# Memory keys, values and one projection computed beside 32 streamed experts

### What is the reference?

```python
x = x + routed_experts(rmsnorm(x, g_ffn), ...)            # 32 experts, top 4, 12.6 MB of weights each
hp = rmsnorm(x, g_ple)
x = x + sigmoid(hp @ w_ple_gate) * (p @ w_ple_proj)       # (256,1024)@(1024,1024), (256,256)@(256,1024)
x = x + 0.5 * swiglu(rmsnorm(x, ffn1_norm), ffn1_w_gu, ffn1_w_down)
x = x + mixers(rmsnorm(x, mix_norm)) @ w_out
m = rmsnorm(mem, mem_kv_norm)                             # mem: 256 x 1024, an input
k, v = split(m @ mem_w_kv, 2)                             # (256,1024)@(1024,2048)
x = x + attention(rmsnorm(x, mem_q_norm) @ mem_w_q, k, v) @ mem_w_o
x = x + 0.5 * swiglu(rmsnorm(x, ffn2_norm), ...)
```

### What was edited?

The ring's order changes: the memory's key and value weights become eight parts of 1 MB, one behind the gate and up parts of each of experts 11 to 18, and the projection's become four parts of 0.26 MB at experts 28 to 31. `beside(n)` computes on them between the two halves of the down product of expert n - 1, into the bank that the gather uses. At experts 6, 7, 9 and 10 the memory is transposed there, one half of it loaded before the experts and the other among them, and at expert 26 `p`. The check for crowded experts stands in front of the sixth expert's gate and up. The ple gate is computed on the raw `x` (times the gain), and the norm's factor is applied as the scale of the sigmoid. The last expert's results are handed over bank by bank (`combine_last`). Moved functions (`spilled`) are left out below.

```diff
@@ Plan: the order of the ring
         for e in range(NE + 1):
             if e < NE:
                 add(("gate_up", e), [("w_gate_up", 2 * k, 2, 0, 2048) for k in range(4)], e, False)
+            if e in MEM_KV:
+                add(("beside", e), [("mem_w_kv_2", 0, 8, (e - MEM_KV[0]) * 256, 256)])
+            if e in PLE_PROJ:
+                add(("beside", e), [("w_ple_proj", 0, 2, (e - PLE_PROJ[0]) * 256, 256)])
             if e:
                 add(("down", e - 1), [("w_down", 4 * k, 4, 0, 1024) for k in range(2)], e - 1, False)
-        for b in range(2):
-            add(("ple_proj", b), [("w_ple_proj", 0, 2, b * 512, 512)])
         for b in range(2):
             add(("ple_gate", b), [("w_ple_gate", 4 * i, 4, b * 512, 512) for i in range(2)])
-        for c in range(4):
-            add(("mem_k", c), [("mem_w_kv_2", 0, 8, c * 256, 256)])
         self.ffn("ffn1")
-        for b in range(2):
-            add(("mem_v", b), [("mem_w_kv_2", 4 * i, 4, 1024 + b * 512, 512) for i in range(2)])
@@ TensorE
+            def tok_both(lT, i, bank, key):
...
+                for h in range(2):
+                    hs, o = slice(h * 128, (h + 1) * 128), PS[:, bank, h * 256:(h + 1) * 256]
+                    for k in range(nk):
+                        e.matmul(o, lT[0][:, k, hs], whi[:, k, :], start=k == 0, stop=False, skip_group_check=True)
+                        e.matmul(o, lT[0][:, k, hs], wlo[:, k, :], start=False, stop=False, skip_group_check=True)
+                        t = e.matmul(o, lT[1][:, k, hs], whi[:, k, :], start=False, stop=k == nk - 1, skip_group_check=True)
+            def beside(n):
...
+                if n in MEM_T:
...
+                        t = e.transpose(PS[:, BM, c * 128:(c + 1) * 128], mem[:, k * 128:(k + 1) * 128], ident)
+                elif n in MEM_KV:
...
+                    (feat if n < MEM_KV[4] else tok_both)(mT, of["beside", n][0], BM, ("beside", n))
+                elif n == P_T:
...
+                else:
...
+                    tok_both(pT, of["beside", n][0], BM, ("beside", n))
             def down(n):
                 for kp in range(2):
+                    if kp:
+                        beside(n + 1)
@@ TensorE, the loop over experts
+                if n == CHECK:
+                    crowded()
                 gate_up(n)
...
+                    if n in MEM_T + (P_T,):
+                        e.wait_ge(*dve["beside", n])
+                    elif n in MEM_KV:
+                        e.wait_ge(*act["beside", n])
                     gather(g + 1, i, BM)
...
-            e.wait_ge(p_in, 16)
-            turn_pair(p_raw, 0, 2, BM, "p_t")
             e.wait_ge(*act["HT", NE - 1])
             down(NE - 1)
-            combine(NE - 1)
+            combine_last()
@@ ScalarE, the ple stage
-                e.activation(normed[:, h, :], x[:, h, :], ACT.Square,
-                             accum_out=ss_of["after"][:, h:h + 1]).then_inc(*act.now(("sq_after", h)))
-                root("after", h, ss_of["after"])
...
+            for nb in range(2):
+                for h in range(2):
+                    squares("after", h, nb, W(2048, 2, D))
+            e.wait_ge(*dve["ms_after"])
+            e.activation(rp, rp, ACT.Sqrt).then_inc(*act.now("root_after"))
...
-                    e.activation(sgate[:, h, b * 512:(b + 1) * 512], PS[:, 2 * b + h, :],
-                                 ACT.Sigmoid).then_inc(*act.now(("ple", b, h)))
+                    e.activation(PS[:, 2 * b + h, :], PS[:, 2 * b + h, :], ACT.Sigmoid,
+                                 scale=rp[:, h:h + 1]).then_inc(*act.now(("ple", b, h)))
@@ ScalarE and VectorE, each expert
+                if n in MEM_KV + PLE_PROJ:
+                    hi_to(of["beside", n][0])
...
+                if n in MEM_KV + PLE_PROJ:
+                    lo_to(of["beside", n][0])
                 e.wait_ge(*pe["gu", n])
```

More of the change, by code:

```diff
@@ L87 @@
 SLOT = 4096
+CHECK = 5
+MEM_T = (6, 7, 9, 10)
+MEM_KV = tuple(range(11, 19))
+P_T, PLE_PROJ = 26, (28, 29, 30, 31)
 class Plan:
@@ L156, in on_vector @@
     def on_vector(self, i):
-        return i < 10 or 23 <= i < 26 or (self.parts[i].name[:3] in ("ffn", "mem") and i % 2 == 0)
+        name = self.parts[i].name
+        if name in ("mem_w_kv_2", "w_ple_proj"):
+            return True
+        if name == "w_ple_gate":
+            return i - self.of["ple_gate", 0][0] in (1, 3)
+        return i < 10 or 23 <= i < 26 or (name[:3] in ("ffn", "mem") and i % 2 == 0)
 class Count:
@@ L345, in build @@
         table_out = stats(1)
-        SUMS = {n: stats(4) for n in ("out", "ple", "mix", "mem", "ffn2", "final")}
+        SUMS = {n: stats(4) for n in ("out", "after", "ple", "mix", "mem", "ffn2", "final")}
         ss_of = {n: stats(2) for n in ("out", "after", "mem_s", "ffn1", "mix", "mem", "ffn2", "final")}
@@ L750, in gate_up @@
                     t.then_inc(*pe.now(("w", w), *([("gu", n)] if kp == 3 else [])))
+            def beside(n):
+                if n not in MEM_T + MEM_KV + (P_T,) + PLE_PROJ:
+                    return
+                e.wait_ge(*dve["XG", (n - 1) // 4 + 1, (n - 1) % 4] if n <= PLE_PROJ[0] else act["beside", n - 1])
+                if n in MEM_T:
+                    j = MEM_T.index(n)
+                    e.wait_ge(*dve["mem_n", j // 2])
+                    for c in range(4):
+                        k = 4 * (j % 2) + c
+                        t = e.transpose(PS[:, BM, c * 128:(c + 1) * 128], mem[:, k * 128:(k + 1) * 128], ident)
+                    t.then_inc(*pe.now(("beside", n)))
+                elif n in MEM_KV:
+                    if n == MEM_KV[0]:
+                        e.wait_ge(*dve["beside", MEM_T[3]])
+                    (feat if n < MEM_KV[4] else tok_both)(mT, of["beside", n][0], BM, ("beside", n))
+                elif n == P_T:
+                    e.wait_ge(p_in, 16)
+                    turn_pair(p_raw, 0, 2, BM, ("beside", n))
+                else:
+                    if n == PLE_PROJ[0]:
+                        e.wait_ge(*dve["beside", P_T])
+                    tok_both(pT, of["beside", n][0], BM, ("beside", n))
             def down(n):
                 for kp in range(2):
+                    if kp:
+                        beside(n + 1)
                     w = of["down", n][kp]
@@ L769, in combine, with combine_last @@
                             t = e.matmul(PS[:, BY + 2 * h + dh, :], PW[n % 2][p0:p0 + 64, h * 128:(h + 1) * 128],
-                                         half[p0:p0 + 64, :], start=False, stop=n == NE - 1, skip_group_check=True)
+                                         half[p0:p0 + 64, :], start=False, stop=False, skip_group_check=True)
                 t.then_inc(*pe.now(("comb", n)))
+            def combine_last():
+                n = NE - 1
+                e.wait_ge(*dve["YR", n])
+                for dh in range(2):
+                    for h in range(2):
+                        p0 = dh * 64
+                        for half in (YRh, YRl):
+                            t = e.matmul(PS[:, BY + 2 * h + dh, :], PW[n % 2][p0:p0 + 64, h * 128:(h + 1) * 128],
+                                         half[p0:p0 + 64, :], start=False, stop=half is YRl, skip_group_check=True)
+                        t.then_inc(*pe.now(("y", h, dh)))
@@ new lines, in spilled @@
+            def spilled(n):
+                e.wait_ge(o_go["pe"], 1)
+                e.sem_clear(o_go["pe"])
+                e.wait_ge(o_bias, 16)
+                e.transpose(PS[:, 5, 0:16], obr, ident[0:16, 0:16]).then_inc(o_pe, 1)
+                for j in range(8):
+                    e.wait_ge(o_dma[j % 2], 32 * (j // 2 + 1))
+                    e.wait_ge(o_v, 2 + 5 * j)
+                    for i in range(2):
+                        for k in range(8):
+                            m = e.matmul(PS[:, 4, i * 256:(i + 1) * 256], ob[j % 2][:, i, k, :], hT32[:, k, :],
+                                         start=k == 0, stop=k == 7)
+                    m.then_inc(o_pe, 1)
+                e.wait_ge(o_v, 2 + 5 * 8)
+                for j in range(4):
+                    e.wait_ge(o_dma[j % 2], 128 + 16 * (j // 2 + 1))
+                    for kk in range(2):
+                        for h in range(2):
+                            for nb in range(2):
+                                m = e.matmul(PS[:, 4 + 2 * h + nb, :], oh[:, 2 * j + kk, h * 128:(h + 1) * 128],
+                                             ob2[j % 2][:, kk, nb * 512:(nb + 1) * 512],
+                                             start=(j == 0 and kk == 0), stop=(j == 3 and kk == 1))
+                    m.then_inc(o_pe, 1)
@@ new lines, in crowded @@
+            def crowded():
+                e.wait_ge(*act["PW", CHECK])
+                e.wait_ge(*act["HT", CHECK - 1])
+                e.wait_ge(*dve["cs", CHECK])
+                e.wait_ge(*dve["counts"])
+                most = e.value_load(cnt[0:1, 32:33], min_val=0, max_val=S)
+                with e.If(most > CAP):
```

(193 more changed lines are left out.)

186 lines of the change are left out of this document (33 added, 153 removed).

### What does the profiler show before the change?

One profiled execution on the slowest core, in us unless ns is written; L12 is line 12 of the kernel. 1 busy time (PEld: TensorE's weight loads), 2 busy tenths in 40 slices (PEclk: granted clock), 3 DMA queues, 4 the chain that ended last, 5 costly groups with the idle time before them and its releaser, 6 DMA issues.

```text
span 1916.5 us, 21028 instructions
## 1 busy us (share of the span) xinstructions
PE 1678.5 (88%) x9327; PEld 1081.6 (56%) x9328; DVE 585.1 (31%) x722; ACT 541.6 (28%) x714; POOL 365.0 (19%) x112
## 2 busy tenths in 40 slices
PE   8988899888888888888888878899998888789997
PEld 6776533323233233232332225899988867779996
DVE  4776411111111111111111013533323854433322
ACT  6564300000000000000000006544445455444441
POOL 0433000000000000000000005333437332214441
PEclk9999999999999999999999998999999888989999
DMA  7426799999999999999999995455545223325552
GB/s 237 159 89 219 264 383 428 427 428 427 427 428 428 427 427 429 427 428 428 426 428 428 427 424 192 144 186 176 196 167 186 67 88 105 127 88 183 189 179 86
DMA packets 123133, 546.45 MB, mean 285 GB/s; under 512 B 5440, under 2 KB 68032, under 8 KB 98368
## 3 DMA queue, kind: packets, MB, share of 16 engines
q1 hardware_dynamic: 121696, 540.43, 71.1%
q0 software_dynamic: 1056, 4.05, 0.8%
q10 hardware_dynamic: 288, 0.59, 0.1%
HBM read 544.00 MB, written 1.05 MB: 284 GB/s over the span
## 4 chain that ended last, share of the span: by engine, by line
PE 58%; DMA 29%; DVE 8%; ACT 4%; issue 1%; POOL 0%; ACTq 0%; DVEq 0%
DMA ring<-in_w_down 28%; PE PS L746 8%; PE PS L758 7%; PE PS L895 6%; PE PS L510 6%; PE PS L511 6%; PE PS L512 6%; PE PS L479 2%; PE PS L480 2%; PE PS L481 2%; PE PS L705 2%; PE PS L769 2%; ACT ring L1107 1%; PE PS L730 1%; PE PS L465 1%; DVE work L2047 1%
## 5 line engine op out<-in xcount | busy, mean ns | idle before, releaser
L746 PE MATMUL PS<-ring,work 128*64 128x512 f32 x2048 | 461.4, 599 | 55.2 <-DMA ring<-in_w_gate_up 55.2
L2188 POOL TENSOR_TENSOR ring<-ring,ring 128x2048 fp32r<-128x2048 f32 (+1 forms) x76 | 347.3, 4580 | 756.1 <-ACT ring L1107 756.0
L746 PEld LDWEIGHTS PS<-ring,work 128*64 128x64 f32 x2048 | 140.3, 137 | 357.0 <-issue 237.5
L758 PE MATMUL PS<-ring,work 128*64 128x512 f32 x1024 | 234.8, 601 | 72.9 <-DMA ring<-in_w_down 42.2
L1107 ACT CAST ring<-ring 128x2048 fp32r<-128x2048 f32 (+1 forms) x130 | 243.3, 1886 | 74.7 <-DMA ring<-in_ffn_w_down 42.7
L510 PE MATMUL PS<-xr,ring 128*128 128x256 f32 x896 | 255.3, 285 | 1.3 <-DVE xr L1569 1.3
L511 PE MATMUL PS<-xr,ring 128*128 128x256 f32 x896 | 254.0, 284 | 0.0
L512 PE MATMUL PS<-xr,ring 128*128 128x256 f32 x896 | 254.0, 283 | 0.0
L758 PEld LDWEIGHTS PS<-ring,work 128*64 128x64 f32 x1024 | 74.4, 137 | 232.3 <-issue 171.3
L1563 DVE TENSOR_TENSOR ring<-ring,ring 128x2048 fp32r<-128x2048 f32 (+1 forms) x54 | 131.7, 2442 | 189.1 <-ACT ring L1107 189.1
L1876 DVE TENSOR_SCALAR work<-PS 128x512 f32<-128x512 f32 x32 | 22.1, 692 | 543.4 <-PE PS L746 543.4
(11 more groups left out here) (372 smaller groups left out, 1844.5 us busy)
## 6 DMA issues: line engine op xcount, KB each, us to landing
ring<-in_w_gate_up SPq DMA_DIRECT2D x128, 2048.0 KB, 20.7
ring<-in_w_down SPq DMA_DIRECT2D x64, 2048.0 KB, 19.5
ring<-in_ffn_w_gu SPq DMA_DIRECT2D x44, 1024.0 KB, 5.1
ring<-in_w_in SPq DMA_DIRECT2D x28, 1024.0 KB, 5.3
ring<-in_ffn_w_down SPq DMA_DIRECT2D x22, 1024.0 KB, 4.9
ring<-in_w_out SPq DMA_DIRECT2D x8, 1024.0 KB, 5.8
ring<-in_mem_w_kv SPq DMA_DIRECT2D x8, 1024.0 KB, 5.2
ring<-in_w_ple_gate SPq DMA_DIRECT2D x4, 1024.0 KB, 6.7
```

What stands on the lines that cost most here:

```text
L746: t = e.matmul(PS[hf * 64:hf * 64 + 64, bank, :], XG[g % 2][:, 2 * kp + kk, i * 64:(i + 1) * 64], chunks(raw(w), w)[:, kk, c0 + hf * 512:c ...
L758: t = e.matmul(PS[dh * 64:dh * 64 + 64, BDN, :], HT[:, kk, kp * 64:kp * 64 + 64], chunks(raw(w), w)[:, kk, dh * 512:(dh + 1) * 512], start ...
L2188: e.tensor_tensor(lo(j), raw(j), hi(j).bitcast(F32), ALU.subtract).then_inc(*pool.now(("lo", j)))
```

### How fast was the old version?

| | |
|---|---|
| median of 3 executions | 1919.41 us (1918.91 to 1919.51) |
| the profiled execution: its time | 1918.43 us |
| its span in the profile | 1916.5 us |
| mean granted TensorE clock | 0.971 |
| busy: PE / DVE / ACT / POOL | 1678.5 / 585.1 / 541.6 / 365.0 us |
| read from HBM | 544.00 MB, 284 GB/s over the span |

### What did the forecast say?

Loads (DMA full at 427 GB/s) set the pace through the experts, PE sets the end behind them. +29 - 36 - 10 = -17 us gives 1902 us, 8 in 10 between 1886 and 1914 us.

### What happened to the run time?

Run time went down by 1.4%.

The changed kernel takes 1892.83 us (median of 4 runs, 1891.16 to 1894.18) against 1919.16 us before (4 runs): ratio 0.9863, 95% interval 0.9846 to 0.9880, so 26 us less. The profiled execution has a span of 1890.1 us.

The account below looks back on a forecast made before the run.

Parts of the forecast that it names:

- The experts: Stretch paced by loads: 10.5 MB more at a full stream, about +24 us, plus 5 us allowance, +29 us in the sum.
- a ring that runs dry: Over the eight experts with key and value parts: +5 us allowed, TensorE needing 33 us against 31.8 us of loads.
- The check at the sixth expert: Among the experts: the moved check for crowded experts costs little, as five slots in flight cover it.
- Experts' end to ffn1: From last down product to ffn1's first matmul: 79 us become 43 without projection, keys and norm ahead of gate, -36 us.
- the norm laid open and the slow clock behind it: Between gate and ffn1: 9 us for the norm that the keys had covered, plus 2 us of slow clock.
- The values behind ffn1: Behind ffn1: 96 matmuls, 22 us, go; the norm they covered, some 10 us, comes out with 2 us restart: -10 us.
- The strongest way to slower: Among the experts: twelve small parts hold 2 MB slots, stream loses 4 us each, 48 us, near 1935 us; slower 0.09.

### Why was the prediction right, and which terms were off?

The prediction was 1902 us with a range of 1886 to 1914; 1892.83 us were measured. The direction and the mechanism held: loads pace the experts, so bytes moved there cost time, and matmuls moved there cost nearly none, while behind the experts TensorE sets the end and gives that time back. It moved further than the point forecast said, by 9 us: 6.4 of them are the values behind ffn1, 3.1 the stretch from the experts' end to ffn1, 3.7 lie further on, and the experts (2.0) and small differences elsewhere (1.8) took some back.

**The main cause.** Keys and values computed beside the experts are the largest part. With them alone put back the kernel took 1905.73 us, 13 us more than the changed one; by the traces the move costs 27.4 us among the experts and gives back 23.8 us between gate and ffn1, 16.4 us behind ffn1 and 2.2 us later. (These parts are of one trace, 2 us above that kernel's median.) The gate that takes x itself is the second part: with the norm put back ahead of it the kernel took 1899.93 us, 7 us more, its runs from 1895.6 to 1904.8. With only keys and values beside the experts (norm and projection behind, as before; the early check and the handover bank by bank kept) it took 1897.07 us. The parts overlap, since the projection's matmuls cover the norm where both are there, so the shares do not add to 26 us exactly. The shares of the projection, the early check and the handover are not settled.

**The experts, forecast +29 us, measured +31.0 us.** Right in size, wrong in one term, and so in part by luck. The forecast took the bytes at the full rate, 24 us, and allowed 5 us for a ring that runs dry because TensorE falls behind. The ring did not run dry, and TensorE was not the limit: with 46 of 48 matmuls of each part left out, the time of experts 11 to 18 fell from 262.9 to 261.1 us only, against 236.4 before (with the two experts behind them 322.7, 319.4 and 295.9 us). The forecast also counted the whole memory among the experts, 1.2 us too much, as half of it is loaded before them (at 171 us). What it missed is the shape of the loads. In the trace's DMA records a 1 KB packet of these parts takes 49.8 ns on its engine and a 16 KB packet of the experts' weights 616 ns in the kernel before (621 ns beside the small ones): 49.8 and 616 ns are 329 and 426 GB/s on 16 engines. The 8192 packets then take 8192 x 49.8 ns / 16 = 25.5 us, and 19.7 us had they gone at the large packets' rate. The measured growth at experts 11 to 18 is 26.5 us. The DMA engines stayed full there, a share of 1.01, before and after and with the matmuls left out. No run loaded the same parts in longer rows, and these rows are also 8 KB apart in HBM, so length is not told apart from distance. The Trainium skill, "DMA: Bandwidth & Descriptors", Specifications, gives 512 B and more as enough for line rate; here rows of 1 KB moved at 77% of what rows of 16 KB did, and the measurement decides.

**The check at the sixth expert, forecast little.** Right: the sixth expert takes 36.1 us and the next one 24.1, together 60.2 against 58.8 us before, and DMA moved 427 GB/s across the stretch, so five slots in flight covered it. Where it was, it cost nothing either: without the check the kernel before took 1918.55 us against 1918.43. The gate stood behind the norm, and the norm's chain on ScalarE and VectorE ended no earlier, as one product on VectorE took 3.92 instead of 1.34 us beside GpSimd's subtractions.

**Experts' end to ffn1, forecast -36 us, measured -39.1 us** (from the last expert's clamp, a VectorE operation right behind its gate and up products, to the gate's first matmul -12.1, the gate's matmuls +1.0, from there to ffn1's first product -28.0). Every element was there: the shorter way to the gate (7.2 us from the last down product, where 7 were counted), the gate (23 where 25 were counted), no keys, the norm laid open and the slow clock behind it (6.1 us idle and 3.3 us of transposes, where 9 and 2 were counted). TensorE, idle from 1220.3 to 1226.4 us, came back at a granted clock of 0.50, which is 1.2 GHz, and 16 transposes took 3.65 us where 16 at the full clock took 1.91 us in the kernel before.

**The values behind ffn1, forecast -10 us, measured -16.4 us.** This is the term that failed. Taking 22 us of matmuls away was right, but the norm that they had covered was put at some 10 us plus 2 us of slow restart, without a row for it; it came to 5.6 us (22 - 16.4). These chain pieces of the changed kernel are that norm:

```profile
1417.18 0.70 DVE xres L1851
1417.91 1.33 ACT work L1170 x4
1419.57 0.75 DVE work L1669
1421.04 0.77 DVE work L1669
1421.94 3.35 PE PS L473 x16
```

TensorE is idle for 4.8 us (1417.18 to 1421.94) and then spends 3.35 us on transposes at a mean granted clock of 0.56, 1.4 us more than the 1.9 us that it needed before. The squares are pieces of 512 columns which follow each half of the residual, so only the last two of the four are left over when ffn1 ends.

**Not forecast at all, -3.7 us further on.** Some 2 us of it can be read. The kernel before had the values' weights arrive just ahead of the mixers, so GpSimd made four low halves back to back there, and VectorE's four small operations ran into it. GpSimd and VectorE of the kernel before, then of the changed one (last column: idle before, and who ended it):

```profile
1461.59 18.35 POOL L2188 TENSOR_TENSOR ring<-ring,ring 128x2048 fp32r<-128x2048 f32 x4
1471.80 8.93 DVE L2062 TENSOR_SCALAR work<-work,stat 128x256 f32<-128x256 f32 x4 [20.43 <-ACT work L1421]
```

```profile
1445.29 4.62 POOL L2281 TENSOR_TENSOR ring<-ring,ring 128x2048 fp32r<-128x2048 f32 x1 [1.14 <-ACT ring L1158]
1451.06 4.58 POOL L2281 TENSOR_TENSOR ring<-ring,ring 128x2048 fp32r<-128x2048 f32 x1 [1.15 <-ACT ring L1158]
1449.29 1.73 DVE L2155 TENSOR_SCALAR work<-work,stat 128x256 f32<-128x256 f32 x4 [20.69 <-ACT work L1492]
```

The same four operations took 8.93 us and 1.73 us. The logarithm behind them started 24.5 us earlier after the change than before, ScalarE's pass ahead of them only 22.5 us. The Trainium skill, "SBUF — State Buffer", SBUF: two separate sides, says that VectorE and GpSimd share one pair of ports under an exclusive lock; these rows agree, though no run here took GpSimd's work away alone. The remaining 1.7 us were not traced.

**The strongest way to slower** that the prediction named, 4 us lost for each small part that holds a large slot, did not happen: DMA kept its share of 1.01 at experts 11 to 18, and experts 28 to 31 took 29.4 to 30.2 us each.

### What carries over to other kernels?

Where one stage is paced by loads and the next by matmuls, move into the first what has many matmuls per byte: here 8.4 MB cost 27 us among the experts and took away 42 us behind them. Price the moved loads by the length of their rows as well as by their bytes, and take the time of such a packet from the trace (here 49.8 ns for 1 KB). What the moved work covered must be priced from the operations that still follow the last matmul, not from the whole norm: a norm built in pieces lays open only its last pieces, plus the transposes at the low clock.

### What did the runs show of the hardware?

- In stretches with all 16 DMA engines busy, HBM loads in 1 KB packets took 49.8 ns each, which is 329 GB/s on 16 engines, and 16 KB packets 616 ns each, which is 426 GB/s. In the kernel before, 1 KB packets beside ffn1 took 49.4 ns each, with the engines busy 55% of the time.
- Four VectorE operations of 128x256 floats took 8.93 us while GpSimd ran 4.6 us subtractions back to back, and 1.73 us where one of those was ending (0.6 us of overlap). One VectorE product of 128x1024 floats took 3.92 us beside such subtractions; a like one right behind it, with GpSimd idle, took 0.75 us.
- A stop of TensorE of 7.6 us for the check (that expert took 36.1 us, the next 24.1 us) cost the loads nothing: 427 GB/s from 340 to 400 us, 428 without it.
